# One decoder step: the sample stage's matmuls with 128-column stationary operands and eight moving columns, and the prompt indexer's units two per k-step

## The chip, the cores and the metric

The kernel runs on one core of one Trainium2 chip. The metric is the device time of one execution in microseconds (us); smaller is better. Engines are named as in the profile: PE is the matmul engine (PEld its loads of the stationary operand), DVE the vector engine, ACT the scalar engine, POOL GpSimd, SP the engine that here only issues transfers (SPq its queue). A record is one instruction of the trace; an fp32 matmul is two records, a transpose one.

## The reference, cut to what matters

One layer for a prompt (1024 tokens) and for eight samples of one token each, whose keys and values lie in a paged cache (8 samples x 4 pages x 128 keys). The change touches the indexer of the prompt (scores of every query against all keys, from which a top-k is kept) and the whole attention of the samples:

```python
def indexer_scores(q_idx, w_idx, k_idx):
    s = jnp.einsum('bthd,bsd->bths', q_idx, k_idx) * (IDX_DIM ** -0.5)
    return jnp.einsum('bths,bth->bts', jax.nn.relu(s), w_idx * (N_IDX_HEADS ** -0.5))
...
def dsa_sample(...):                      # 8 samples, past = 4 pages of 128
    k_idx_past = cache_idx_k[page_table].reshape(db, past, IDX_DIM)
    ...
    sc = indexer_scores(q_idx, w_idx, k_idx_all)
    _, idx = lax.top_k(sc, topk)          # topk = 128
    ...                                   # 8 heads x 64: softmax(q . k + bias) . v over the kept keys
```

Then follow the output projection, a cross-attention and an FFN of width 2816, all matmuls with weights streamed from memory.

## The kernel before, in words

Each engine has one program, written out by hand; the order on an engine is the order of its code, and the engines meet at semaphores. Along the time axis of the profiled execution: norm and set-up to 128 us; the input projection, 75 chunks (`in_chunk`, line 2131; 25 weight slots by three pieces of 344 columns) to 449 us; the sample stage on PE to 601 us; the prompt's attention to some 785 us; output projection, cross-attention and FFN to the end.

A chunk is 8 k-steps of three matmuls (`gemm`, line 2022). In chunks 16 to 25 one indexer unit stands behind each k-step: two matmuls of up to 512 columns on PE (lines 2128 and 2129), a relu on ACT (line 1070), a weighted sum into `sc` on DVE (lines 1489 and 1492); there are 80 units and two buffers at each step of the hand-over. When the last is in, DVE and ACT search a threshold bit by bit for the prompt's top-k. ACT's steps are placed between its other work by the table `BIT_STEPS`, which says behind which chunk how many stand. Masks follow (`masked`).

The sample stage on PE has these parts.
- Indexer (lines 2205 to 2226): for each of the 8 samples four transposes of cache pages, one score matmul of 8 x 512 (line 2219), a relu on ACT, and a `combine` matmul of 8 x 512 (line 2203) that weights the heads and places the sample's row. The sum goes to DVE for the top-k.
- Page loop (lines 2229 to 2243): for each of 32 pages of cached keys four transposes (`tr`, line 2020), a copy on ACT, and four matmuls into 64 rows with 128 moving columns (line 2241; `qbd` is the stationary operand and holds the 8 heads of one sample in 8 of 64 columns, zero elsewhere).
- Self logits (line 2247): 32 matmuls with one moving column.
- Mask and bias (2255, 2256), softmax on DVE and ACT, transposes of the probabilities.
- Values (lines 2263 and 2267): 33 matmuls into 64 x 512 that accumulate over all samples; then a copy, four transposes and copies by DVE into the layout of the next stage (`s_att`).

The transfers of cached pages are issued by SP, one page each: 32 of keys through four buffers (line 692, each waits until PE has transposed the page four before), 32 of values through four buffers of one sample each. Behind them, once `s_att` is set, SP issues the table `bt` of relative biases and then the prompt's values `v`, on which the prompt's attention waits (line 2295 `v_in`; the P.V matmuls are line 2303).

## Time and profile before

| | us |
|---|---|
| median of 3 runs | 1843.23 (1843.18 to 1850.88) |
| the profiled execution | 1848.77, its span 1847.0 |
| PE busy in it | 1678.3 (91%) |
| DVE, POOL, ACT busy | 1106.0, 787.1, 656.4 |
| chain that ended last, by engine | PE 81%, issue 5%, DVE 5%, ACT 4% |

The span runs from the first to the last instruction. The chain follows the work that ended last back through what released it. A granted clock of 1.00 is TensorE at 2.4 GHz, of 0.50 at 1.2 GHz.

### The profile page before, as it was taken

To read this page: it belongs to the slowest core of one execution; us is meant where nothing else is said; L and a number is where in the kernel's file an instruction comes from. 1 tells how busy PE (TensorE), PEld (TensorE's weight loads), DVE (VectorE), ACT (ScalarE), POOL (GpSimd) and SP (SyncE) were. 2 spreads that over 40 slices of the span, in tenths; PEclk is the share of its full clock that TensorE was granted. 3 is DMA by queue.
4 is the path that set the end of the run, shared out by engine and by line. 5 is a ranking of instruction groups with operands and counts; after the bars stand their busy time and mean duration, and the time that the engine had idled before them with its cause. 6 is when DMAs were issued, how large, how long until landed. Compare 5 with 4: busy or idle time off the path is not lost.

```text
span 1847.0 us, 27778 instructions
## 1 busy us (share of the span) xinstructions
PE 1678.3 (91%) x10191; PEld 1532.3 (83%) x10191; DVE 1106.0 (60%) x1818; ACT 656.4 (36%) x1436; POOL 787.1 (43%) x439
## 2 busy tenths in 40 slices
PE   5479999999898799968999789999999999999998
PEld 3379889997372578758898689999999999999998
DVE  0463689999964477655764774455455455455466
ACT  4334568582221565341333343132032032122123
POOL 0412124423997388528631124344344334434431
PEclk9689999999697799979997889999999999999999
DMA  7301122222253200224431011111111111111112
GB/s 256 103 18 41 46 58 67 58 76 78 66 163 91 69 1 1 66 84 114 126 110 40 2 45 58 47 48 45 48 54 37 57 47 41 52 46 47 47 39 97
DMA packets 150722, 119.61 MB, mean 65 GB/s; under 512 B 11108, under 2 KB 132188, under 8 KB 150322
## 3 DMA queue, kind: packets, MB, share of 16 engines
q1 hardware_dynamic: 140437, 111.15, 19.7%
q10 hardware_dynamic: 10157, 6.67, 1.2%
q8 instruction: 90, 1.47, 0.3%
q14 instruction: 38, 0.31, 0.1%
HBM read 102.46 MB, written 16.00 MB: 64 GB/s over the span
## 4 chain that ended last, share of the span: by engine, by line
PE 81%; issue 5%; DVE 5%; ACT 4%; POOL 2%; DMA 2%; SPq 1%; ACTq 0%; DVEq 0%; POOLq 0%
PE ps L2028 57%; PE ps L2020 5%; PE ps L2321 3%; PE ps L2303 3%; PE ps L2267 2%; POOL w_lo L772 1%; PE ps L2609 1%; PE ps L2241 1%; PE ps L2045 1%; PE ps L2128 1%; PE ps L2203 1%; PE ps L2219 1%; PE ps L2129 1%; POOL w_hi L770 1%; PE ps L2457 1%
## 5 line engine op out<-in xcount | busy, mean ns | idle before, releaser
L2028 PE MATMUL ps<-h_hi,w_hi 128*128 128x344 f32 (+3 forms) x1784 | 581.3, 326 | 25.6 <-POOL w_lo L772 10.6
L2028 PE MATMUL ps<-h_lo,w_hi 128*128 128x344 f32 (+3 forms) x1784 | 575.5, 323 | 0.0
L2028 PE MATMUL ps<-h_hi,w_lo 128*128 128x344 f32 (+3 forms) x1784 | 575.2, 322 | 0.0
L770 POOL TENSOR_SCALAR w_hi<-w_raw 128x1024 fp32r<-128x1024 f32 (+1 forms) x125 | 141.0, 1128 | 872.9 <-PE ps L2028 693.3
L2028 PEld LDWEIGHTS ps<-h_hi,w_hi 128*128 128x128 f32 (+1 forms) x1784 | 338.4, 190 | 33.8 <-DVE xT L1752 12.6
L2028 PEld LDWEIGHTS ps<-h_lo,w_hi 128*128 128x128 f32 (+1 forms) x1784 | 338.5, 190 | 2.6
L2028 PEld LDWEIGHTS ps<-h_hi,w_lo 128*128 128x128 f32 (+1 forms) x1784 | 338.6, 190 | 0.4
L772 POOL TENSOR_TENSOR w_lo<-w_raw,w_hi 128x1024 fp32r<-128x1024 f32 (+1 forms) x125 | 334.2, 2674 | 10.4
L1955 DVE TENSOR_TENSOR xT<-xT,ps 128x344 f32<-128x344 f32 x240 | 123.0, 513 | 152.7 <-PE ps L2028 152.1
L1936 DVE SCALAR_TENSOR_TENSOR up_conv<-up,fw,up_conv 128x1024 f32<-128x1024 f32 x44 | 61.2, 1391 | 205.7 <-ACT upl L1380 205.7
L2028 PE MATMUL ps<-g_hi,w_hi 128*128 128x344 f32 (+2 forms) x528 | 169.7, 321 | 3.2 <-DVE xT L1955 3.2
L2028 PE MATMUL ps<-g_lo,w_hi 128*128 128x344 f32 (+2 forms) x528 | 169.8, 322 | 0.0
L2028 PE MATMUL ps<-g_hi,w_lo 128*128 128x344 f32 (+2 forms) x528 | 169.7, 321 | 0.0
L816 POOL TENSOR_TENSOR conv_sum_p<-conv_sum_p,conv_product_p 128x1024 f32<-128x1024 f32 x58 | 136.9, 2360 | 4.8
L1389 ACT ACTIVATE g_hi<-up_conv 128x1032 fp32r<-128x1032 f32 x22 | 23.5, 1066 | 321.5 <-DVE up_conv L1946 316.2
L1377 ACT ACTIVATE up<-ps 128x344 f32<-128x344 f32 (+1 forms) x132 | 61.7, 468 | 203.0 <-PE ps L2028 104.8
L2028 PEld LDWEIGHTS ps<-g_hi,w_hi 128*128 128x128 f32 x528 | 99.9, 189 | 3.5 <-DVE xT L1955 3.5
L1577 DVE TENSOR_SCALAR_CACHE_REDUCE hits<-sc,th_cand,th_less 128x768 uint8<-128x768 f32 (+1 forms) x124 | 100.9, 870 | 1.1
L2028 PEld LDWEIGHTS ps<-g_hi,w_lo 128*128 128x128 f32 x528 | 99.9, 189 | 0.0
L2028 PEld LDWEIGHTS ps<-g_lo,w_hi 128*128 128x128 f32 x528 | 99.7, 189 | 0.0
L1635 DVE SCALAR_TENSOR_TENSOR ps<-u,cw,ps 128x512 f32<-128x512 f32 x116 | 87.4, 754 | 2.5
L1378 ACT ACTIVATE up_conv<-ps,fw 128x344 f32<-128x344 f32 (+1 forms) x132 | 85.9, 651 | 0.0
(365 smaller groups left out, 2731.9 us busy)
## 6 DMA issues: line engine op xcount, KB each, us to landing
w_raw<-in_w_up SPq DMA_DIRECT2D x44, 512.0 KB, 3.7
w_raw<-in_w_in SPq DMA_DIRECT2D x24, 512.0 KB, 3.6
w_raw<-in_w_o SPq DMA_DIRECT2D x24, 512.0 KB, 4.0
w_raw<-in_w_down SPq DMA_DIRECT2D x22, 512.0 KB, 3.7
s_k_page<-in_cache_k SPq DMA_DIRECT2D x32, 256.0 KB, 2.8
s_v_pages<-in_cache_v SPq DMA_DIRECT2D x32, 256.0 KB, 2.9
x_spill<-xT SPq DMA_DIRECT2D x1, 4128.0 KB, 12.5
x_tok<-in_x_prompt SPq DMA_DIRECT2D x2, 2048.0 KB
```

The lines of the kernel that those rows point to most:

```text
L770: pool.tensor_scalar(view(wh), view(wr), 1.0, 0.0, ALU.mult, ALU.add).then_inc(w_hi, 1)
L772: pool.tensor_tensor(view(wl), view(wr), view(wh).bitcast(F32), ALU.subtract).then_inc(w_lo, 1)
L816: self_.link(pool.tensor_tensor(yp[:, 0:w], yp[:, 0:w], yx[:, 0:w], ALU.add))
L1377: act.activation(e[:, 2 + t0:2 + t1], src, ACT.Copy)
L1378: ins = act.activation(y_[:, cols], src, ACT.Identity, scale=fw[:, 2, bass.ds(tile, 1)], bias=fw[:, 3, bass.ds(tile, 1)])
L1577: dve.tensor_scalar(hit(b), srow(b), col(cand, b), col(less, b), ALU.is_ge, ALU.add, accum_out=col(cnt, b)).then_inc(th_cnt, 1)
L1635: dve.scalar_tensor_tensor(out=acc if j else y[:, m, t0:t0 + 512], in0=u[:, m, j + t0:j + t0 + 512], scalar=cw[:, CT * j + m:CT * j + m + ...
L1936: dve.scalar_tensor_tensor(out=y_[:, 0:S], in0=e[:, 1:1 + S], scalar=w(1), in1=y_[:, 0:S], op0=ALU.mult, op1=ALU.add)
L1955: dve.tensor_tensor(xT[:, m, cols], xT[:, m, cols], ps[:, DOWN_BANKS[n % 5], 0:CH], ALU.add).then_inc(res_c, 1)
L2020: return pe.transpose(out, in_, ident[q:q + n, q:q + n])
L2028: mm = pe.matmul(out, view(w)[:, k, m0:m0 + m], x(k), start=(k == 0 and q == 0), stop=(k == ktiles - 1 and q == 2))
L2303: mm = pe.matmul(ps[:, 6 + b % 2, h * DH:(h + 1) * DH], pt[n % 2][:, k, :], v_[:, k, h * DH:(h + 1) * DH], start=(k == 0), stop=(k == b))
```

## The change

It does this:
- Two indexer units stand behind each k-step, so all 80 lie in chunks 16 to 20; ACT's search steps move from chunks 28 to 65 to chunks 22 to 59.
- Sample indexer: the transposed page is the stationary operand (64 x 128) and the sample's 8 query columns move, so that scores come out with keys on the partitions. One relu serves all 8 samples; DVE multiplies by weights (which a matmul with `ones` and a diagonal `wdiag` spreads over the partitions), reduces over heads, and five instructions on PE (`index_scores`) turn the result back. They stand in the page loop at page 4. The `combine` matmuls are gone.
- Page loop: the transposed page is stationary (128 x 128) and 8 columns of `qbd` move. Self logits, eight moving columns on a one-column stationary operand, stand before the loop; after it ACT copies the transposed logits and PE turns them with five transposes.
- Values: each sample and each of four column tiles has one matmul for its own key and four for its pages, 128-column stationary, 8 moving. Results are in the layout wanted; the copy and the four transposes at the end are gone.
- Transfers: six value buffers instead of four; `v` is issued in the page loop (behind page 11 and four waits), `bt` once the probabilities are transposed (`sp_t`).
- POOL's clearing of the two large operands is replaced by one of the small `qbd` at the start; one DVE copy moves to ACT; DVE's convolution taps are placed differently (`TAPS_SAMPLE`, `TAPS_IN`).

```diff
-BIT_STEPS = {28: 1, 29: 1, 30: 1, 31: 2, 33: 1, 34: 1, 36: 1, 37: 2, 39: 1, 40: 1, 41: 1, 42: 1, 43: 1}
-BIT_STEPS.update({x: 1 for x in (49, 50, 51, 52, 53, 54, 55, 56, 58, 59, 60, 61, 62, 63, 64, 65)})
+BIT_STEPS = {x: 1 for x in (22, 23, 24, 25, 26, 27, 28, 29, 30, 33, 34, 36, 37)}
+BIT_STEPS.update({x: 1 for x in (42, 45, 46, 47, 51, 52, 53, 54, 55, 56, 58, 59)})
+BIT_STEPS.update({31: 2, 43: 2, 49: 2})
 assert sum(BIT_STEPS.values()) == 31
 
 
 def idx_units_in(x):
 
-    n0 = KT * (x - IDX_FIRST)
-    return [n for n in range(n0, n0 + KT) if 0 <= n < len(IDX_UNITS)]
+    n0 = 2 * KT * (x - IDX_FIRST)
+    return [n for n in range(n0, n0 + 2 * KT) if 0 <= n < len(IDX_UNITS)]
...
-TAPS_SAMPLE, TAPS_IN = (32, 24, 20), (0, 0, 1, 1, 1, 1, 1, 1)
+TAPS_SAMPLE, TAPS_IN = (16, 4, 24), (1, 1, 1, 1, 1, 1, 2, 2)
...
         def v_pages(b):
             if b == 2:
                 sp.wait_ge(w_lo, SLOT_O + 1)
+            if b == 4:
+                sp.wait_ge(masked, 1)
+                sp.wait_ge(si_c, 1)
             for q in range(NPG):
-                sp.dma_start(vpg[b % 4][:, q, :], A["cache_v"][0, bass.ds(page(NPG * b + q), 1)].rearrange("a p h d -> p (a h d)")).then_inc(v4_in[b % 4], 16)
-
-        for r in range(2):
-            sp.wait_ge(kv_out[r], 64)
+                sp.dma_start(vpg[b % 6][:, q, :], A["cache_v"][0, bass.ds(page(NPG * b + q), 1)].rearrange("a p h d -> p (a h d)")).then_inc((v4_in + pages_in)[b], 16)
+
         for i in range(DB * NPG):
             if i >= 4:
                 sp.wait_ge(sk_t, i - 3)
             sp.dma_start(kpg[i % 4][:, :], A["cache_k"][0, bass.ds(page(i), 1)].rearrange("a p h d -> p (a h d)")).then_inc(k_in[i % 4], 16)
             if i == 3 * NPG - 1:
+                for r in range(2):
+                    sp.wait_ge(kv_out[r], 64)
                 sp.wait_ge(si_t, DB)
+                sp.wait_ge(masked, 1)
+                sp.dma_start(v_[:, :, :], o["v_prompt"][0, 0].rearrange("(t p) h d -> p t (h d)", p=P)).then_inc(v_in, 16)
             if i == 4 * NPG - 1:
-                sp.wait_ge(si_w, DB)
-            if i % NPG == NPG - 1 and i // NPG < 4:
+                sp.wait_ge(si_w, 1)
+            if i % NPG == NPG - 1 and i // NPG < 6:
                 v_pages(i // NPG)
-        for b in range(4, DB):
-            sp.wait_ge(sv_t, b - 3)
-            v_pages(b)
-
-        sp.wait_ge(s_att, 1)
+        sp.wait_ge(sp_t, 1)
         toeplitz = bass.AP(toep_d.tensor, P - 1, [[NH * 384 - 1, P], [384, NH], [1, 2 * P]])
         sp.dma_start(bt[:, :, :], toeplitz).then_inc(bt_in, 16)
-        for r in range(2):
-            sp.wait_ge(kv_out[r], 64)
-        sp.dma_start(v_[:, :, :], o["v_prompt"][0, 0].rearrange("(t p) h d -> p t (h d)", p=P)).then_inc(v_in, 16)
+        for b in range(6, DB):
+            sp.wait_ge(sv_t, b - 5)
+            v_pages(b)
         sp.wait_ge(qk, N_ITEMS)
...
+        act.wait_ge(si_s, DB + 1)
+        act.activation(srl[:, :, :].rearrange("p a h -> p (a h)"), ps[:, 2, 0:DB * NPG * NH], ACT.Relu, scale=DH ** -0.5).then_inc(si_r, 1)
...
+        act.wait_ge(sk_s, DB * NPG)
+        act.activation(slf[:, :], ps[0:1, 4, 256:320], ACT.Copy)
+        act.activation(slT[:, :], ps[:, 4, 0:256], ACT.Copy).then_inc(sl_c, 1)
...
+        def sample_scores():
+            dve.wait_ge(si_r, 1)
+            dve.tensor_tensor(rsw[:, :], rself[:, :], wT[:, :], ALU.mult).then_inc(si_d, 1)
+            dve.wait_ge(si_r, 2)
+            weights = ps[:, 3, 0:64].rearrange("p (b h) -> p b h", b=DB)
+            for q in range(NPG):
+                of = slice(q, DB * NPG, NPG)
+                ins = dve.tensor_tensor(sps[:, of, :], srl[:, of, :], weights, ALU.mult)
+            self_.link(ins)
+            dve.tensor_reduce(ssT[:, :, :].rearrange("p q b -> p b q"), sps[:, :, :].rearrange("p (b q) h -> p b q h", q=NPG), AX.X,
+                              ALU.add).then_inc(si_d, 1)
+
...
-                 after=lambda k: idx(units[k]) if k < len(units) else None).then_inc(g_done, 1)
-            for n in units[KT - 1:]:
+                 after=lambda k: [idx(n) for n in units[2 * k:2 * k + 2]]).then_inc(g_done, 1)
+            for n in units[2 * KT - 2:]:
...
-        def combine(n):
-            pe.wait_ge(si_r, n + 2)
-            pe.matmul(ps[0:DB, 6, :], wsel[:, n, :], rsm[n % 2][:, 0:PAST], start=(n == 0), stop=(n == DB - 1)).then_inc(si_w, 1)
-
+        pe.matmul(ps[:, 3, 0:64], ones[0:NH, :], wdiag[:, :, :].rearrange("k b h -> k (b h)"), start=True, stop=True)
         pe.wait_ge(si_c, 1)
         for b in range(DB):
-            mm = pe.matmul(ps[0:NH, 4, b:b + 1], qis[:, b, :], kws[0:DH, b:b + 1], start=True, stop=True)
+            mm = pe.matmul(ps[0:NH, 3, 64 + b:65 + b], qis[:, b, :], kws[0:DH, b:b + 1], start=True, stop=True)
         mm.then_inc(si_s, 1)
+        for b in range(DB + 1):
+            if b < DB:
+                pe.wait_ge(pages_in[b // 2], 16 * 2 * NPG)
+                if b >= 2:
+                    pe.wait_ge(si_c, b)
+                for q in range(NPG):
+                    mm = tr(ps[0:DH, b % 2, q * P:(q + 1) * P], kip[:, NPG * b + q, :])
+                mm.then_inc(si_t, 1)
+            if b >= 1:
+                n = b - 1
+                pe.wait_ge(si_c, n + 2)
+                for q in range(NPG):
+                    at = (NPG * n + q) * NH
+                    mm = pe.matmul(ps[:, 2, at:at + NH], kis[n % 2][:, q * P:(q + 1) * P], qis[:, n, :], start=True, stop=True)
+                mm.then_inc(si_s, 1)
+
+        def index_scores():
+            pe.wait_ge(si_d, 1)
+            pe.matmul(ps[0:DB, 7, 0:1], rsw[:, :], ones[0:NH, 0:1], start=True, stop=True)
+            pe.wait_ge(si_d, 2)
+            for q in range(NPG):
+                mm = tr(ps[0:DB, 6, q * P:(q + 1) * P], ssT[:, q, :])
+            mm.then_inc(si_w, 1)
+
+        pe.wait_ge(qbd_ok, 1)
         for b in range(DB):
-            pe.wait_ge(kip_in[b // 2], 16 * 2 * NPG)
-            if b >= 2:
-                pe.wait_ge(si_c, b)
-            for q in range(NPG):
-                mm = tr(ps[0:DH, b % 2, q * P:(q + 1) * P], kip[:, NPG * b + q, :])
-            mm.then_inc(si_t, 1)
-            pe.wait_ge(si_c, b + 2)
-            if b >= 2:
-                pe.wait_ge(si_r, b)
-            pe.matmul(ps[0:NH, 2 + b % 2, :], qis[:, b, :], kis[b % 2][:, :], start=True, stop=True).then_inc(si_s, 1)
-            if b == 1:
-                pe.wait_ge(si_r, 1)
-                for n in range(DB):
-                    pe.matmul(ps[0:DB, 7, 0:1], wsel[:, n, :], rself[:, n:n + 1], start=(n == 0), stop=(n == DB - 1))
-            if b >= 1:
-                combine(b - 1)
-        combine(DB - 1)
-
-        pe.wait_ge(qbd_ok, 1)
+            for m in range(CT):
+                pe.matmul(ps[0:1, 4, 256 + b * NH:256 + (b + 1) * NH], kT_[:, m, S + b:S + b + 1], qbd[:, m, b, :],
+                          start=(m == 0), stop=(m == CT - 1))
         for n in range(DB * NPG + 1):
+            if n == 4:
+                index_scores()
             if n < DB * NPG:
                 pe.wait_ge(k_in[n % 4], 16 * (n // 4 + 1))
-                if n >= 2:
-                    pe.wait_ge(sk_c, n - 1)
+                pe.wait_ge(sk_c, n - 1) if n >= 2 else pe.wait_ge(si_c, DB + 1)
                 for m in range(CT):
                     mm = tr(ps[:, n % 2, m * P:(m + 1) * P], kpg[n % 4][:, m * P:(m + 1) * P])
                 mm.then_inc(sk_t, 1)
             if n >= 1:
                 b, q = divmod(n - 1, NPG)
                 pe.wait_ge(sk_c, n)
+                at = q * 64 + b * NH
                 for m in range(CT):
-                    mm = pe.matmul(ps[0:64, 4, q * P:(q + 1) * P], qbd[:, m, b * 64:(b + 1) * 64], kpt[(n - 1) % 2][:, m, :],
-                                   start=(n == 1 and m == 0), stop=(n == DB * NPG and m == CT - 1))
+                    mm = pe.matmul(ps[:, 4, at:at + NH], kpt[(n - 1) % 2][:, m, :], qbd[:, m, b, :], start=(m == 0), stop=(m == CT - 1))
                 mm.then_inc(sk_s, 1)
 
-        for b in range(DB):
-            for m in range(CT):
-                mm = pe.matmul(ps[0:64, 3, 0:1], qbd[:, m, b * 64:(b + 1) * 64], kT_[:, m, S + b:S + b + 1],
-                               start=(b == 0 and m == 0), stop=(b == DB - 1 and m == CT - 1))
+        pe.wait_ge(sl_c, 1)
+        tr(ps[0:64, 3, 0:1], slf[:, :])
+        for q in range(NPG):
+            mm = tr(ps[0:64, 2, q * P:(q + 1) * P], slT[:, q * 64:(q + 1) * 64])
         mm.then_inc(sl_t, 1)
...
-        pe.matmul(ps[0:64, 2, :], pdT[:, :], ksm[:, 1, :], start=True, stop=False)
         for b in range(DB):
-            pe.wait_ge(v4_in[b % 4], 64 * (b // 4 + 1))
-            for q in range(NPG):
-                mm = pe.matmul(ps[0:64, 2, :], spT[:, (b * NPG + q) * 64:(b * NPG + q + 1) * 64], vpg[b % 4][:, q, :],
-                               start=False, stop=(b == DB - 1 and q == NPG - 1))
+            pe.wait_ge((v4_in + pages_in)[b], 64 if b < 4 else 16 * 2 * NPG + 64)
+            for m in range(CT):
+                out, cols = ps[:, 7, 256 + (m * DB + b) * NH:256 + (m * DB + b + 1) * NH], slice(m * P, (m + 1) * P)
+                pe.matmul(out, ksm[:, 1, cols], pdT[:, b * NH:(b + 1) * NH], start=True, stop=False)
+                for q in range(NPG):
+                    mm = pe.matmul(out, vpg[b % 6][:, q, cols], spT[:, q * 64 + b * NH:q * 64 + (b + 1) * NH], start=False, stop=(q == NPG - 1))
             mm.then_inc(sv_t, 1)
-        pe.wait_ge(sl_c, 1)
-        for m in range(CT):
-            mm = tr(ps[:, 7, 256 + m * 64:256 + (m + 1) * 64], adds[:, m * P:(m + 1) * P])
-        mm.then_inc(sv_t, 1)
```

On PE in the page loop, before the change: rows of one page each, transposes of `s_k_page` (line 2020), then the logits (line 2241) of the page before, out of the transposed copy `s_kT`.

```order
L2020 MATMUL ps<-ident,s_k_page_193 128x128 [waits sk_c,k_in2]
L2020 MATMUL ps<-ident,s_k_page_193 128x128 x3
L2241 MATMUL ps<-s_kT_181,s_q_heads 64x128 [waits sk_c]
L2241 MATMUL ps<-s_kT_181,s_q_heads 64x128 x3
L2020 MATMUL ps<-ident,s_k_page_194 128x128 [waits sk_c,k_in3]
L2020 MATMUL ps<-ident,s_k_page_194 128x128 x3
L2241 MATMUL ps<-s_kT_180,s_q_heads 64x128 [waits sk_c]
L2241 MATMUL ps<-s_kT_180,s_q_heads 64x128 x3
```


The same place after the change, pages 2 to 4, with `index_scores` between them (its lines are 2242 and the transposes of `s_scores_T`).

```order
L2038 MATMUL ps<-ident,s_k_page_198 128x128 [waits sk_c,k_in2]
L2038 MATMUL ps<-ident,s_k_page_198 128x128 x3
L2267 MATMUL ps<-s_q_heads,s_kT_185 128x8 [waits sk_c]
L2267 MATMUL ps<-s_q_heads,s_kT_185 128x8 x3
L2038 MATMUL ps<-ident,s_k_page_199 128x128 [waits sk_c,k_in3]
L2038 MATMUL ps<-ident,s_k_page_199 128x128 x3
L2267 MATMUL ps<-s_q_heads,s_kT_184 128x8 [waits sk_c]
L2267 MATMUL ps<-s_q_heads,s_kT_184 128x8 x3
L2242 MATMUL ps<-ones,s_self_weighted 8x1 [waits si_d]
L2038 MATMUL ps<-ident,s_scores_T 8x128 [waits si_d]
L2038 MATMUL ps<-ident,s_scores_T 8x128 x3
L2038 MATMUL ps<-ident,s_k_page_196 128x128 [waits sk_c,k_in0]
```


Each page keeps its four transposes and its four matmuls (eight records); their output is 128 x 8 in place of 64 x 128, and five instructions were put in once.

On PE at the first values, before the change: the transposed probabilities, the own key's matmul, then the pages of `s_v_pages`.

```order
L2020 MATMUL ps<-ident,s_self_prob 8x64
L2263 MATMUL ps<-ksm,s_self_probT 64x512 [waits sp_c]
L2267 MATMUL ps<-s_v_pages_195,s_probsT 64x512 [waits v4_in0]
L2267 MATMUL ps<-s_v_pages_195,s_probsT 64x512 x3
L2267 MATMUL ps<-s_v_pages_196,s_probsT 64x512 [waits v4_in1]
L2267 MATMUL ps<-s_v_pages_196,s_probsT 64x512 x3
```


The same place after the change.

```order
L2038 MATMUL ps<-ident,s_self_prob 8x64
L2292 MATMUL ps<-s_self_probT,ksm 128x8 [waits v4_in0,sp_c]
L2294 MATMUL ps<-s_probsT,s_v_pages_200 128x8 x4
L2292 MATMUL ps<-s_self_probT,ksm 128x8
L2294 MATMUL ps<-s_probsT,s_v_pages_200 128x8 x4
L2292 MATMUL ps<-s_self_probT,ksm 128x8
L2294 MATMUL ps<-s_probsT,s_v_pages_200 128x8 x4
```


A sample that had four matmuls of 512 columns (one more served all samples) has twenty of eight columns, and the group with its own wait (`v4_in`) is one sample in both.

## Rows read from the trace of the kernel before

**Rows 1.** Windows on PE: start and end us, length, busy us (records), granted clock, DMA share, GB/s.
```profile
171.00:250.00 79.00, 73.75 (x419) 1.00 0.16 45
450.00:456.00 6.00, 4.54 (x46) 1.00 0.49 160
460.00:487.00 27.00, 23.60 (x41) 0.50 0.02 8
526.00:548.00 22.00, 22.00 (x167) 1.00 0.50 150
553.00:567.00 14.00, 7.69 (x30) 0.50 0.00 1
613.00:618.00 5.00, 5.00 (x23) 0.50 0.00 2
...
967.00:969.00 2.00, 2.00 (x20) 1.00 0.23 63
974.00:980.00 6.00, 6.00 (x30) 0.50 0.00 0
```

**Rows 2.** The page: the granted TensorE clock in 40 slices, and the chain's engines.
```profile
PEclk9689999999697799979997889999999999999999
...
PE 81%; issue 5%; DVE 5%; ACT 4%; POOL 2%; DMA 2%; SPq 1%; ACTq 0%; DVEq 0%; POOLq 0%
```

**Rows 3.** Chain of waits, 444 to 492 us: start us, us, engine, output, line, records.
```profile
by line: PE ps L2203 27.9%; PE ps L2219 27.6%; PE ps L2020 18.0%; PE ps L2028 10.5%; ACT s_idxT L1108 10.0%; issue 1.6%; PE ps L2207 1.1%; PE ps L2223 1.0%; PE ps L2241 0.8%; ACT qx L958 0.7%; ACTq L1091 0.7%; ACT kws L1093 0.5%
...
443.93 5.05 PE ps L2028 x32
...
450.11 0.54 PE ps L2207 x16
...
468.43 1.87 PE ps L2219 x2
470.30 1.80 PE ps L2203 x2
472.10 1.00 PE ps L2020 x4
```

**Rows 4.** Chain of waits, 489 to 613 us, the same columns.
```profile
489.83 1.90 PE ps L2020 x8
491.73 1.90 PE ps L2241 x8
...
535.30 1.02 PE ps L2241 x8
536.32 0.59 PE ps L2020 x4
...
550.03 4.49 PE ps L2247 x64
...
565.54 1.96 PE ps L2263 x2
567.50 30.44 PE ps L2267 x64
...
601.03 11.01 DMA v<-out_v_prompt
```

**Rows 5.** Chain of waits, 944 to 982 us, at the cross-attention's sample values.
```profile
966.33 4.42 PE ps L2457 x32
...
973.72 6.92 PE ps L2457 x32
```

**Rows 6.** DVE's groups of line 1492 and 1489, 171 to 252 us.
```profile
L1492 DVE SCALAR_TENSOR_TENSOR sc<-rr,wj,sc 128x512 f32<-128x512 f32 (+1 forms) x70 | 52.9, 777 | 19.0 <-ACT rr L1070 18.5
...
L1489 DVE TENSOR_SCALAR sc<-rr,wj 128x512 f32<-128x512 f32 (+3 forms) x10 | 4.3, 438 | 8.7 <-ACT rr L1070 8.7
```

**Rows 7.** SP's queue in order of time: start us, us, line, transfer, count.
```profile
507.33 3.60 SPq L685 DMA_DIRECT2D s_v_pages<-in_cache_v  x4
511.70 3.63 SPq L692 DMA_DIRECT2D s_k_page<-in_cache_k  x4
```

**Rows 8.** DVE in order of time: start us, us, line, operation, [idle before <- releaser].
```profile
606.19 0.29 DVE L1717 CUSTOM_DVE_ANT_0 logits<-ps,bt 128x128 f32<-128x128 f32 x1 [5.68 <-DMA bt<-toep_d]
```

More of the change, by code:

```diff
@@ L248 @@
 ITEMS = [(b, h) for b in range(NB) for h in range(NH)]
-N_ITEMS, N_LATE, N_PAGES, N_SV = len(ITEMS), sum(1 for b, _ in ITEMS if b >= 4), DB * NPG, DB + 1
+N_ITEMS, N_LATE, N_PAGES, N_SV = len(ITEMS), sum(1 for b, _ in ITEMS if b >= 4), DB * NPG, DB
 def build(nc, a, o):
@@ L440, in build @@
     qis = rc.take("qis", [64, DB, NH])
-    wsel = rc.take("wsel", [NH, DB, DB])
+    wT = rc.take("s_w_T", [NH, DB])
+    wdiag = rc.take("s_w_diag", [NH, DB, NH])
     rself = rc.take("s_relu_self", [NH, DB])
+    rsw = rc.take("s_self_weighted", [NH, DB])
+    qbd = rc.take("s_q_heads", [P, CT, DB, NH])
     r = rh.again()
@@ L449, in build @@
     kis = [r.take(f"s_idxT{i}", [DH, PAST]) for i in range(2)]
-    rsm = [r.take(f"s_relu{i}", [NH, KEYS]) for i in range(2)]
-    assert kis_at + 8 * S <= r.at - rh.start
+    srl = r.take("s_relu", [P, DB * NPG, NH])
+    sps = r.take("s_products", [P, DB * NPG, NH])
+    ssT = r.take("s_scores_T", [P, NPG, DB])
+    r = rh.again(CT * 4 * T)
     ssc = r.take("s_scores", [DB, KEYS])
@@ L455, in build @@
     kpt = [r.take(f"s_kT{i}", [P, CT, P]) for i in range(2)]
-    qbd = r.take("s_q_heads", [P, CT, DB * 64])
-    spT = r.take("s_probsT", [P, DB * (NPG * 64 + NH)])
+    slT = r.take("s_logits_T", [P, NPG * 64])
+    slf = r.take("s_logits_self", [1, 64])
+    r = rh.again(CT * 4 * T + 2 * NH * 2 * P * 4)
+    spT = r.take("s_probsT", [P, NPG * 64])
     pd = r.take("s_self_prob", [64, 8])
@@ L468, in build @@
            r.take("s_v_pages1", [P, NPG, DA])]
-    vpg += [rw.again(4096).take("s_v_pages2", [P, NPG, DA]), rh.again(kis_at).take("s_v_pages3", [P, NPG, DA])]
+    vpg += [rw.again(4096).take("s_v_pages2", [P, NPG, DA]), rh.again(kis_at).take("s_v_pages3", [P, NPG, DA]),
+            rxz.again(lg_at).take("s_v_pages4", [P, NPG, DA]), r.take("s_v_pages5", [P, NPG, DA])]
+    assert kis_at + 8 * S <= CT * 4 * T
     r = rxz.again(sc_at)
@@ L554, in build @@
     block = ctx.enter_context(nc.Block())
-    kip_in = [sem(f"kip_in{i}") for i in range(4)]
+    pages_in = [sem(f"pages_in{i}") for i in range(4)]
     srb_in, srb_ok, qbd_ok = sem("srb_in"), sem("srb_ok"), sem("qbd_ok")
@@ L560, in build @@
     wsel_ok, qbd_z = sem("wsel_ok"), sem("qbd_z")
-    si_t, si_c, si_s, si_r, si_w = (sem("si_" + x) for x in "tcsrw")
+    si_t, si_c, si_s, si_r, si_d, si_w = (sem("si_" + x) for x in "tcsrdw")
     smask, sk_t, sk_c, sk_s, sl_c, sl_t, sb_t, sb_c = (sem(x) for x in ("smask", "sk_t", "sk_c", "sk_s", "sl_c", "sl_t", "sb_t", "sb_c"))
@@ L1049, in _ @@
                     act.wait_ge(in_c, 15)
-                    act.wait_ge(wsel_ok, 1)
-                    flat = wsel[:, :, :].rearrange("h b c -> h (b c)")
-                    act.activation(flat[:, 0:64:9], kw[64:72, S:T], ACT.Copy, scale=R8).then_inc(wsel_ok, 1)
+                    act.activation(wT[:, :], kw[64:72, S:T], ACT.Copy, scale=R8).then_inc(wsel_ok, 1)
             elif kind == "ki":
@@ L1094, in _ @@
         act.wait_ge(si_s, 1)
-        act.activation(rself[:, :], ps[0:NH, 4, 0:DB], ACT.Relu, scale=DH ** -0.5).then_inc(si_r, 1)
-        for b in range(DB + 1):
-            if b == 4:
+        act.wait_ge(si_t, 1)
+        act.activation(rself[:, :], ps[0:NH, 3, 64:64 + DB], ACT.Relu, scale=DH ** -0.5).then_inc(si_r, 1)
+        for b in range(DB):
+            act.wait_ge(si_t, b + 1)
+            if b >= 2:
+                act.wait_ge(si_s, b)
+            act.activation(kis[b % 2][:, :], ps[0:DH, b % 2, :], ACT.Copy).then_inc(si_c, 1)
+            if b == 3:
                 act.wait_ge(in_c, 3 * NIN)
@@ L2452, in sample_values @@
         def sample_values(b):
-            pe.wait_ge(v4_in[b % 4], 64 * (DB // 4) + 16 * (b // 4 + 1))
+            pe.wait_ge(v4_in[b % 4], 64 + 16 * (b // 4 + 1))
             for m in range(2):
```

44 lines of the change are left out of this document (16 added, 28 removed).

## The prediction

> **What bounds the kernel now.** I read the page first: on the chain that ended last PE holds 81% of the span, and its granted clock is not steady, with a 6 where the sample stage lies [rows 2]. So the question for each part is how long PE's own instructions take, at which clock, and whether PE waits for anything. The windows on PE answer for the clock: full in the input projection, full in the first microseconds of the sample stage, half in the rest of its indexer, full again late in the page loop, half around the softmax and at the start of the prompt's attention [rows 1]. The chain of waits then gives prices. In the sample stage PE follows PE nearly everywhere [rows 3, 4], so a shorter PE there shortens the program. The exception is its end: the prompt's P.V waits until 612.04 for a load of `v` issued at 601.03 [rows 4].
>
> **The price that decides.** The change turns nearly all matmuls of the sample stage into one form: 128 stationary columns, few moving. The trace before has this form once in length, at the cross-attention's sample values (128 x 4, 128 x 128 stationary): the first 32 records take 4.42 us, the next 32 take 6.92 us, 0.216 us each [rows 5]. The windows say why: 20 records in 2.00 us at clock 1.00, so 0.100 us each, and later 30 in 6.00 us at 0.50 with PE busy all the time [rows 1]. The clock fell while PE ran such records without a pause. By contrast the 512-column stream of the values before runs 64 records in 30.44 us, started out of the half-clock stretch around the softmax [rows 4, 1]; 0.476 us each. I take it that a stream with few moving columns doesn't hold the upper level, nor lift TensorE out of the lower one, however busy the engine reads. Page loop and values are then priced at 0.216 us a record, with 0.100 as the other bound.
>
> **Part by part.**
>
> Sample indexer. Before, from 450.11 to 489.83: 39.7 us, at half clock some 5.3 us a sample (1.00 transposes, some 0.6 waiting for ACT's copy, 1.87 and 1.80 the two 512-column matmuls) [rows 3, 4]. ACT's copy holds 10.0% of a chain of 48 us over 8 samples, hence the 0.6. After, a sample is four transposes and eight records, and the copy is hidden by the next sample's transposes. At full clock 0.59 + 0.80 = 1.4, at half 1.00 + 1.73 = 2.73 (the transposes at full clock from the page loop's 0.59). The clock held to about 457 before [rows 1], so I give four samples the first price and four the second: 16.5, plus 0.54 for the self scores, 0.2 for the weights' matmul and 1.2 for the two copies at the ends: 18.5. Gain **-21**. Bounds: all at full clock 13.1 (-27), all at half 23.8 (-16).
>
> `index_scores`: five instructions, once, at the price of four transposes at half clock and one more: **+1.2**; DVE's products come well before page 4, since its multiply and reduce are a few small operations (bound +4 if PE waits).
>
> Self logits: 64 records, 4.49 us [rows 4], with one stationary column in place of 64. I keep the price, moved ahead of the loop: **0** (bound -3).
>
> Page loop. Before, 489.83 to 550.03: 60.2 us. Its first pages ran at half clock (eight transposes 1.90, eight records 1.90), the later at full (0.59 and 1.02) [rows 4, 1]. What lifted the clock there was 128 moving columns in every record. After, eight records of a page have 8, the transposes alone keep 128, and the loop begins behind an indexer and self logits that are sparser than before. So a page costs 0.95 + 8 x 0.216 = 2.68 us, 32 pages 85.8: **+25.6**. SP issues a page of keys and one of values in two turns of 3.6 us per four pages, 4.37 us from turn to turn [rows 7], so 1.09 a page: with 2.2 a page it stays under 2.68, and its new waits (`masked`, `kv_out`, `si_t`) are past by page 11. Bounds for the loop: -7 (clock full, SP binding, worked out under the rivals) and +30 (with 4 for a stall at the SP waits).
>
> Behind the loop: a copy of the logits on ACT and five transposes that did not exist, on the path since softmax needs them: 1.25 for the transposes at half clock and 0.6 to 1 for the copies: **+2** (0 to 4). The softmax itself is untouched.
>
> Values, from the transposes' end at 565.54 to the prompt's first P.V at 612.04: 46.5 us, of which 1.96 + 30.44 are values, 3.1 the copy, transposes and copies, 11.01 the wait for `v` [rows 4]. After: 160 matmuls, 320 records, 320 x 0.216 = 69.1; 1.5 for the copies into `s_att`, half of the 3.1, since DVE still makes them; and about 3 from the first Q.K to the first P.V. That head was hidden by the load of `v`; DVE's first bias addition, which waited 5.68 us for `bt`, came at 606.19 [rows 8], so 5.85 from there to P.V is its upper bound and 0.5 its lower. Sum 73.6: **+27**. In it the early load of `v` is a gain of 8 that the longer stream swallows. Bounds: 0.200 a record (from the window) +22, 0.100 a record -10.
>
> Input projection. PE: a chunk without units is 24 records at 5.05/32 us: 3.8 us [rows 3]. The ten chunks with units are 73.75 us busy of 79.00 [rows 1], so 80 units cost 36 and the five denser chunks 19 + 36 = 55 on PE. DVE needs 52.9 + 4.3 = 57.2 for the same units [rows 6]: it becomes the slower of the two by 2. The other five chunks run bare, 19: 76 in place of 79, less what the hand-over costs. **0** (-5 to +8). The search that starts some 18 us earlier, the smaller POOL clearing and the moved taps lie beside PE's matmuls and end nothing.
>
> Sum: -21 + 1.2 + 25.6 + 2 + 27 = +35. Against the profiled execution's 1848.8 that is 1883.6. It stood 5.5 over the median of 1843.2, so I forecast **1878** for the median (1866 to 1896 for this case alone, from the bounds of the values, the stall and the dense chunks).
>
> The Trainium skill speaks here ("TensorE: Matmul & The Clock Gate", section "LDWEIGHTS (loading the stationary operand)"): the load takes its column count over 1.2, in ns, whatever the clock. By that, an estimate, 128 columns are 107 ns, which agrees with the 0.100 at clock 1.00 [rows 1] and not with the 0.216 measured at 0.50 [rows 5]; the sum by it is that of the first rival.
>
> **The rivals.**
>
> *Flat load price (faster).* A record of this form costs about 0.100 us at either clock, and the second half of [rows 5] was slow for a reason of its own, such as another wait. Then the indexer is 8 x (1.00 + 0.80) + 1.9 = 16.3 (-23), the loop 32 x (0.95 + 0.80) = 56 (-4), the values 32 + 4.5 = 36.5 (-10): with +3.2 in all -34, so 1809. A clock that stays at 1.00 throughout gives much the same: -27, -7, -10 and +3, 1802. For them speaks that the form ran at 0.100 at first; against, that PE was busy 6.00 of 6.00 us at half clock. It decides if a record of the values costs under some 0.11 us. Chance 0.10, time 1802 to 1815. That flat price is the rule of the skill's section named above.
>
> *The loop keeps the clock, the values lose it.* The 32 x 4 transposes have 128 moving columns and run beside little else; the page loop before did climb to 1.00 [rows 1]. Then SP sets the pace: 57 pages (32 keys, 24 values, one for `v`) less 8 ahead of the loop, at 1.09: 53.4, and some 57 with the waits: -3 instead of +25.6, so 1849. Against it: at full clock the records of 8 columns are the same that lost the clock in [rows 5]. Chance 0.12, 1838 to 1860.
>
> *DVE starves PE behind the dense units.* Before, DVE waited 19.0 + 8.7 us for ACT's relu within 79 us [rows 6], and two buffers lie at each step. If each unit still loses a part of that, 8 to 14 us come on top: 1886 to 1892. Chance 0.08.
>
> My forecast keeps 0.70. Below 1842 lie the flat-price cases and the lower edge of the second, 0.13; above 1898 some 0.05 of the first: the range is **1842 to 1898**. Half a per cent is 9.2 us, about what a measurement of this kernel can tell from no change. Faster by over that: 0.10. Within it (1834 to 1852): 0.08, most of the second rival. Slower: 0.82.
>
> **What the profile after would show.** Values: 320 records in 60 to 70 us, with windows at 0.50 throughout; a page of the loop at about 2.7 us, PE following PE. The sample indexer in 17 to 20 us. `v` landed long before P.V. In chunks 16 to 20 a DVE almost without idle time and PE with some. Wrong if the clock in the page loop or the values reads 1.00, if pages follow at some 1.8 us with PE waiting for SP's transfers, or if the values' records take near 0.1 us.

## The result and the profile after

The changed kernel takes 1897.0 us (median of 4, 1893.7 to 1899.8) against 1843.2 us: ratio 1.028, 95% interval 1.025 to 1.032. It is slower by 2.8%, at the upper end of the range forecast (1842 to 1898): 1 us within it, with one of the four executions above it.

The page of the changed kernel: granted clock in 40 slices.

```profile
PEclk9689999998555599988998989999999999999999
```

Where one 6 stood [rows 2] there are now four 5s in a row: from slice 10 to 13, some 190 us, TensorE is at its lower level (0.50, 1.2 GHz).

When the stages start is read from the lines of PE. Columns of the changed kernel's rows: line, output and operands, records, duration min/median/max in ns, first and last start in us, forms.

```profile
L2146 PE MATMUL ps<-ki_hi,qi_split x80: 221/412/796, 172.8 to 237.0; 128*128 128x512 f32 x48, 128*128 128x384 f32 x16, 128*128 128x128 f32 x8, 128*128 128x256 f32 x8
L2219 PE MATMUL ps<-s_w_diag,ones x2: 270/294/319, 460.0 to 460.2; 8*128 8x64 f32 x2
L2251 PE MATMUL ps<-s_q_heads,kT x64: 169/172/173, 481.9 to 483.5; 128*1 128x8 f32 x64
L2267 PE MATMUL ps<-s_q_heads,s_kT x256: 221/361/380, 485.4 to 566.3; 128*128 128x8 f32 x128
L2292 PE MATMUL ps<-s_self_probT,ksm x64: 357/367/378, 579.9 to 652.2; 8*128 8x8 f32 x64
L2294 PE MATMUL ps<-s_probsT,s_v_pages x256: 361/361/382, 580.4 to 654.0; 128*128 128x8 f32 x128
L2325 PE MATMUL ps<-v,probsT x576: 222/275/444, 659.2 to 834.0; 128*128 128x64 f32 x192
```

From them and [rows 3, 4] the difference of the two spans, 1895.0 less 1847.0, comes apart (the first unit before is the first record of line 2128; the last logits end 0.36 us behind their start):

| stage | before | after | difference | forecast |
|---|---|---|---|---|
| up to the first prompt indexer unit | 169.8 | 172.8 | +3.0 | 0 |
| from there to the sample stage | 280.3 | 287.2 | +6.9 | 0 |
| sample indexer | 39.7 | 21.9 | -17.8 | -21 |
| self logits, page loop, `index_scores` | 64.7 | 84.7 | +20.0 | +26.8 |
| behind the loop to the first value | 11.0 | 13.3 | +2.3 | +2 |
| values to the first P.V | 46.5 | 79.3 | +32.8 | +27 |
| the rest | 1234.9 | 1235.8 | +0.9 | 0 |
| sum | | | +48.1 | +35 |

The first row can't be put down to the change: in the kernels below, which begin the same way, the first unit starts anywhere from 168.7 to 173.2. In the last row the prompt's attention is 3.7 us longer and what follows it 2.7 shorter; there, too, executions of the same code differ by more.

PE's windows of the changed kernel (columns as in [rows 1]):

```profile
450.00:460.00 10.00, 9.45 (x61) 1.00 0.00 0
460.00:470.00 10.00, 9.57 (x63) 0.66 0.67 193
484.00:500.00 16.00, 16.00 (x81) 0.50 0.54 155
500.00:520.00 20.00, 17.03 (x84) 0.50 0.88 310
540.00:560.00 20.00, 20.00 (x99) 0.50 0.43 123
580.00:600.00 20.00, 20.00 (x87) 0.50 0.34 105
620.00:640.00 20.00, 20.00 (x88) 0.50 0.00 1
```

The clock falls in the indexer and doesn't come back in the page loop nor in the values. From 500 to 520 PE waits once, 3.0 us, for pages of keys (DMA share 0.88); in the other later windows it is busy 100%, and from 520 on the loop runs without a wait and still at 0.50. That is the forecast's main step.

One tile of the values in order of time, changed kernel (the record that is repeated 32 times):

```profile
599.02 1.88 PE L2294 MATMUL ps<-s_probsT,s_v_pages 128*128 128x8 f32 x8
600.82 0.59 PE L2292 MATMUL ps<-s_self_probT,ksm 8*128 8x8 f32 x2
601.34 1.88 PE L2294 MATMUL ps<-s_probsT,s_v_pages 128*128 128x8 f32 x8
```

From 599.02 to 601.34 are 2.32 us for ten records, 0.232 each; 32 tiles are 74.3.

### The profile page after: what moved, and what is told of

It reads as the page before. It is cut to its first block, busy times and chain, and to the rows that moved or that the text cites. A ratio compares the mean times of both kernels' runs of the same rounds, so it can differ in the third digit from the quotient of the medians.

```text
span 1895.0 us, 28321 instructions
## 1 busy us (share of the span) xinstructions
PE 1735.4 (92%) x10470; PEld 1637.8 (86%) x10470; DVE 1102.6 (58%) x1824; ACT 650.5 (34%) x1428; POOL 781.5 (41%) x437
## 4 chain that ended last, share of the span: by engine, by line
PE 55%; issue 4%; DVE 2%; POOL 2%; ACT 1%; DMA 1%; DVEq 0%; POOLq 0%; ACTq 0%
PE ps L2046 42%; PE ps L2343 3%; PE ps L2038 3%; PE ps L2325 3%; PE ps L2631 1%; POOL w_lo L783 1%; PE ps L2479 1%; POOL w_hi L781 1%; DMA w_raw<-in_w_o 1%; PE ps L2362 0%; DVE c_h L1802 0%; PE ps L2445 0%; PE ps L2378 0%; PE ps L2470 0%; PE ps L2423 0%
```

## The experiments

Each kernel ran with runs of the kernel before on the same chip, and its ratio is to those; "changed" stands for the changed kernel (1.028). E1 to E3 undo one part each; with a part go the placings that it needs (E1: the search's steps, E2: the number of value buffers).

**E1, one indexer unit per k-step.**

```diff
-                 after=lambda k: [idx(n) for n in units[2 * k:2 * k + 2]]).then_inc(g_done, 1)
+                 after=lambda k: idx(units[k]) if k < len(units) else None).then_inc(g_done, 1)
...
-    n0 = 2 * KT * (x - IDX_FIRST)
+    n0 = KT * (x - IDX_FIRST)
```

> The changed kernel with one indexer unit behind each k-step again, in chunks 16 to 25, and the search's steps back at their old chunks; all else as changed. Theory A (the two units per k-step hold PE up by ACT's relu and DVE's sum, as the denser chunks show +10 us of which 2.6 come back later): 7 to 8 us faster than the changed kernel's 1897, about 1889. Rival (the later part of the stage needs the earlier search, so the time comes back as a wait for the masks): no change, 1897, or slower.

Measured: 1883.4, ratio 1.020 (1.016 to 1.024). About 15 us come off where 7 to 8 were expected. The trace has 11 of them in two parts: from the first unit to the sample stage 279.7 in place of 287.2 (as expected), and 3.6 us in the sample indexer, which was not touched: its 18.3 in place of 21.9 go with the clock. PE's windows of this kernel, whose stage begins at 452.5:

```profile
452.00:460.00 8.00, 7.11 (x67) 1.00 0.54 167
460.00:462.00 2.00, 2.00 (x11) 0.53 0.77 225
```

The upper level lasts for its first 8 us here, for the first 3 in the changed kernel (0.66 over ten). So the dense units and the earlier search together cost 7.5, and 3.6 hang on the moment at which the clock falls. That moment goes with the units (or the search, which moves with them): the stage takes 18.3 to 18.7 us in each of the kernels below with one unit per k-step and 21.6 to 22.0 in each with two (a wait of 2.2 us for ACT's copies, which the old page loop brings, taken off). Why it does is open. The last 3 us lie behind the prompt's attention, where E1 changes nothing and executions differ by as much. Nothing waited for the later masks.

**E2, the values in their old form.** Zero-padded probabilities, 512 columns moving, the copy and the transposes at the end; five value buffers.

```diff
-                pe.matmul(out, ksm[:, 1, cols], pdT[:, b * NH:(b + 1) * NH], start=True, stop=False)
...
+                mm = pe.matmul(ps[0:64, 2, :], spT[:, (b * NPG + q) * 64:(b * NPG + q + 1) * 64], vpg[b % 5][:, q, :],
```

> The changed kernel with the values stage in its old form: 64 rows out, the page's 512 columns moving, probabilities padded with zeros, copy and transposes at the end; five value buffers; v and bt loaded early as changed. Theory A (a record with 128 stationary and 8 moving columns costs 0.23 us at the lower clock level, and its stream holds TensorE at that level; a wide stream doesn't): values from 74.4 us to 32 to 36, plus 3 for copies, the kernel 36 to 40 us faster than the changed one, 1857 to 1861. Rival B (the stage is at the lower level whatever it runs, since it comes out of the softmax's idle time): 64 records at 0.86 us are 55, so 16 to 19 us faster, 1878 to 1881.

Measured: 1851.3, ratio 1.003 (1.001 to 1.005): 47 us come back, more than theory A's 36 to 40. From the first value to the first P.V are 37.0 us in place of 79.3. PE's windows of this kernel, at the start of its values:

```profile
568.00:579.00 11.00, 5.78 (x15) 0.50 0.08 13
580.00:584.00 4.00, 4.00 (x6) 0.55 0.42 145
584.00:588.00 4.00, 4.00 (x10) 1.00 0.22 63
```

It enters the stage at 0.50 like the changed kernel (first record at 577.7) and is at 1.00 some 6 us later. The 64 records of the pages are busy for 29.7 us. Rival B is out: what runs in the stage decides, not the idle time ahead of it.

**E3, the page loop in its old form.** Padded `qbd`, 128 columns moving, self logits behind.

```diff
-                    mm = pe.matmul(ps[:, 4, at:at + NH], kpt[(n - 1) % 2][:, m, :], qbd[:, m, b, :], start=(m == 0), stop=(m == CT - 1))
+                    mm = pe.matmul(ps[0:64, 4, q * P:(q + 1) * P], qbd[:, m, b * 64:(b + 1) * 64], kpt[(n - 1) % 2][:, m, :],
```

> The changed kernel with the page loop in its old form (64 rows out, 128 moving columns, zero-padded stationary operand, self logits behind the loop, no transposes of the logits). Theory A (8 moving columns keep the loop at the lower clock level): the loop climbs to the upper level again, 60 to 62 us plus 4.5 self logits, instead of 82.8 plus 1.8 plus 2 for the transposes: 19 to 22 us faster than the changed kernel, 1875 to 1878. Rival (the shorter, sparser indexer ahead of it keeps the loop low): 32 pages at 2.85 us, 91, so 6 us or more slower, 1903.

Measured: 1884.6, ratio 1.019 (1.016 to 1.022): 17 us by the ratios, 12 in the traces from the start of the sample stage to the first value (119.9 to 108.1), less than theory A's 19 to 22; the rival is out. The rows of this kernel say why, a group of PE in the loop and two windows:

```profile
L2034 PE MATMUL ps<-ident,s_k_page 128*128 128x128 f32 x120 | 21.3, 304 | 11.8 <-DMA s_k_page<-in_cache_k 11.8
...
500.00:510.00 10.00, 6.49 (x48) 1.00 0.96 320
510.00:520.00 10.00, 5.72 (x32) 0.66 0.88 315
```

The loop does come to 1.00, and then PE waits 11.8 us for pages of keys (5.2 in the kernel before): the DMA engines are 96% and 88% busy, and the changed order has `v` and eight more value pages in the same stretch. In PE's wait the clock falls once more.

**E4, wide matmuls added in the values.** Each of 32 tiles gets one more.

```diff
+                mm = pe.matmul(ps[0:64, 2, :], ident[:, 0:64], vpg[b % 6][:, 0, :], start=True, stop=True)
```

> The changed kernel with work added: behind each of the 32 tiles of the values one more fp32 matmul (2 records, 512 moving columns, out of a page that is there, into a bank that nobody reads). Theory A (the clock sets the price of the short records): the wide matmuls lift the granted clock to 1.00; a tile is 10 records at 0.10 plus 2 at 0.43, 1.86 us, 32 tiles some 60 to 66 us instead of 74.4, the kernel 8 to 14 us faster than the changed one in spite of the added work, 1883 to 1889. Rival C (the price belongs to the form, its load of 128 columns or its accumulation, at any clock): 2.33 plus 0.86 per tile, 102 us, 1925; and if the clock stays at 0.50 in spite of them: 2.33 plus 1.71, 129 us, 1952.

Measured: 1955.3, ratio 1.059. Theory A's expectation was wrong: the clock stayed down. PE's window of this kernel in the middle of the values:

```profile
600.00:650.00 50.00, 50.00 (x142) 0.50 0.09 26
```

The stage took 133 us, the 129 of the last case. So one wide matmul among ten short records does not lift TensorE, and the price at 1.00 was still not seen in this stage. E6 and E7 were made for that.

**E6, a burst ahead of the values,** and **E7, the burst and four wide matmuls behind each tile.**

```diff
+        for _ in range(10):
+            pe.matmul(ps[0:64, 2, :], ident[:, 0:64], vpg[0][:, 0, :], start=True, stop=True)
...
+                for _ in range(4):
+                    mm = pe.matmul(ps[0:64, 2, :], ident[:, 0:64], vpg[b % 6][:, 0, :], start=True, stop=True)
```

The second part of the diff is E7's alone.

> The changed kernel with ten fp32 matmuls added directly ahead of the values (20 records, 512 moving columns each, into a bank nobody reads). Theory A (the clock sets the price): the clock rises to 1.00 within the burst, as it did 3 to 6 us into the old values; the first short records after it cost 0.10 us at 1.00, then, some 3 to 5 us on, the clock falls and the rest cost 0.23 again: the short records end some 5 us sooner after their start than the 74.4 of the changed kernel. Rival C (the price belongs to the form): 0.23 from the first, 74.4 us whatever the clock shows.

> As the run before, and four more such matmuls (8 records) behind each tile of the values, so that more than three quarters of the stage's time is wide streaming. Theory A: the clock stays at 1.00 throughout; a tile is 10 short records at 0.10 and 8 wide ones at 0.43, 4.4 us, 32 tiles 141 us. If the clock falls in spite of it: 2.33 plus 6.9, 295 us. Rival C with the clock at 1.00: 2.33 plus 3.4, 184 us.

Measured: E6 1920.4 (one run), E7 1994.6 (one run). PE in order of time, E6:

```profile
576.48 10.31 PE L2290 MATMUL ps<-s_v_pages,ident 128*64 128x512 f32 x20 [0.57 <-ACT s_self_probT L1135]
586.71 0.38 PE L2295 MATMUL ps<-s_self_probT,ksm 8*128 8x8 f32 x2
587.03 1.06 PE L2297 MATMUL ps<-s_probsT,s_v_pages 128*128 128x8 f32 x8
588.02 0.38 PE L2295 MATMUL ps<-s_self_probT,ksm 8*128 8x8 f32 x2
588.33 1.06 PE L2297 MATMUL ps<-s_probsT,s_v_pages 128*128 128x8 f32 x8
589.32 0.38 PE L2295 MATMUL ps<-s_self_probT,ksm 8*128 8x8 f32 x2
589.63 1.76 PE L2297 MATMUL ps<-s_probsT,s_v_pages 128*128 128x8 f32 x8
591.32 0.59 PE L2295 MATMUL ps<-s_self_probT,ksm 8*128 8x8 f32 x2
591.84 1.88 PE L2297 MATMUL ps<-s_probsT,s_v_pages 128*128 128x8 f32 x8
```

This is the case in nine lines. The first two tiles behind the burst take 1.31 and 1.30 us, in the third the clock falls, and from the fourth on a tile is 2.33 as in the changed kernel. All of them take 72.2 us, 2 less than there and not the 5 expected. Same instructions, same operands: the clock sets the price, and the short records themselves lose it within 4 us. E7's windows and a tile of it:

```profile
620.00:700.00 80.00, 80.00 (x300) 1.00 0.05 14
...
644.18 0.38 PE L2295 MATMUL ps<-s_self_probT,ksm 8*128 8x8 f32 x2
644.49 1.06 PE L2297 MATMUL ps<-s_probsT,s_v_pages 128*128 128x8 f32 x8
645.48 3.65 PE L2299 MATMUL ps<-s_v_pages,ident 128*64 128x512 f32 x8
```

With the clock held, the ten short records take 1.30 us (644.18 to 645.48) in every tile. Rival C is out; the stage takes 153 us where theory A had 141. Most of it is the price: 0.130 is more than the 0.100 that the forecast took for the upper level from records with four moving columns [rows 1, 5]. Even there the new values would be, as an estimate, 32 x 1.30 = 42 us, against 29.7 for the old form.

**E5, what is left when the three parts are undone** (E1 to E3 together; the new sample indexer, the early loads and the moved taps stay), and **E5b, the same with `v` and the fifth sample's pages issued behind the loop.** The diff is E5b against E5.

```diff
             if i == 3 * NPG - 1:
-                for r in range(2):
-                    sp.wait_ge(kv_out[r], 64)
                 sp.wait_ge(si_t, DB)
-                sp.wait_ge(masked, 1)
-                sp.dma_start(v_[:, :, :], o["v_prompt"][0, 0].rearrange("(t p) h d -> p t (h d)", p=P)).then_inc(v_in, 16)
...
+        sp.dma_start(v_[:, :, :], o["v_prompt"][0, 0].rearrange("(t p) h d -> p t (h d)", p=P)).then_inc(v_in, 16)
+        v_pages(4)
         sp.wait_ge(sp_t, 1)
```

> The changed kernel with the three parts undone that cost time in the runs so far (two units per k-step, the 8-column page loop, the 8-column values): what is left of the change is the new sample indexer and the early loads of v and bt. The undone parts gave 15, 47 and 14 us each against the same kernel before; if they add, 1897 less 76 is 1821, faster than before by 1.2%. Theory A, from the stages: indexer 18 to 22 and the load of v 8 to 9 us, less 6 to 7 that the load of v and of more value pages costs the faster loop (it waited 11.8 us for pages of keys): 1821 to 1826. Rival (the gains overlap, since the shorter indexer only makes PE wait for SP's pages): 1835 or more.

> As the run before, but v and the fifth sample's value pages are issued behind the page loop, where PE is at the mask and the softmax. Theory A (in the faster loop the transfers of v and of pages compete with the pages of keys): the loop is 60 to 62 us instead of 67, v still lands before its use: 5 to 7 us faster than the run before, 1815 to 1820. Rival (the loop waits for SP's issue of pages and not for what else is moved): no difference, or slower, if v comes too late.

Measured: E5 1835.4, ratio 0.993 (0.991 to 0.996); its runs lie between 1826.9 and 1839.5, so its median sides with the rival and its profiled execution (1826.9) with theory A. The stages tell more: from the first unit to the first P.V it takes 423.4 us against 442.3 in the kernel before, a gain of 18.9 where theory A had 20 to 25, so the gains don't vanish in waits for pages (8.3 us in place of 5.2). What both left out is the prompt's attention, 176.9 from the first to the last P.V in place of 171.1, with the changed kernel's taps in it (see E10). E5b 1824.9, ratio 0.988 (0.985 to 0.991): 10 us less than E5 by the medians where 5 to 7 were expected, though not down to the 1815 to 1820 that were built on E5's sum. In the loop of E5b, PE's wait for pages of keys is 2.6 us, against 8.3 in E5:

```profile
L2041 PE MATMUL ps<-ident,s_k_page 128*128 128x128 f32 x120 | 20.8, 299 | 2.6 <-DMA s_k_page<-in_cache_k 2.6
```

The loop is 60 us from the first to the last page's logits, 67 in E5; `v` lands while PE is at the mask, and its 11 us at the end [rows 4] are gone.

**E8, the two units of a k-step apart,** and **E9, the same in E5b with the early search.**

```diff
-                if after and k < ktiles - 1:
-                    after(k)
+                    if after and k < ktiles - 1 and q > 0:
+                        after(k, q - 1)
```

> The changed kernel with the two indexer units of a k-step placed apart, one behind its second matmul and one behind its third, instead of both behind the third. Theory A (the dense chunks are held by the hand-over, PE to ACT to DVE and back through two buffers, and not by DVE's throughput, whose busy time of 53 us lies under the stretch's 64.3): spread units let part of the round trip pass under a matmul, and the stretch from the first to the last unit shrinks to 57 to 61 us. Rival (DVE's or ACT's own time sets it, or every unit costs one round trip wherever it stands): 64 us again.

> The version with the new sample indexer, the old page loop and values and v issued behind the loop (1825), now with the units two per k-step, placed apart as in the run before, and the search's steps at their early places. Theory A: if the spread units bring the five dense chunks to 58 us, the input projection ends 2 to 5 us later to 2 us sooner than with one unit per k-step; nothing later waits for the masks: 1823 to 1831. Rival (the earlier search frees DVE and ACT for later work, which pays even at equal chunks): 1815 to 1820.

Measured: E8 1898.7 (one run); first to last unit 64.5 us, no change, so theory A's way out doesn't work. E9 1829.0, ratio 0.989 (0.987 to 0.991), the same as E5b within the intervals. Its trace has the cost of the dense units as before (7.8 us up to the sample stage, 3.2 in the sample indexer), and 8 us less in later stages, most of it behind the prompt's attention; what gives them back is open. The pace of the dense chunks in the changed kernel, lines in order of time (a k-step is 1.48 us):

```profile
206.27 1.15 DVE L1495 SCALAR_TENSOR_TENSOR sc<-rr,wj,sc 128x512 f32<-128x512 f32 x2 [0.33 <-ACT rr L1077]
...
207.12 0.87 ACT L1077 ACTIVATE rr<-ps 128x512 f32<-128x512 f32 x2 [0.61 <-PE ps L2147]
...
207.75 1.15 DVE L1495 SCALAR_TENSOR_TENSOR sc<-rr,wj,sc 128x512 f32<-128x512 f32 x2 [0.33 <-ACT rr L1077]
```

DVE waits 0.33 for ACT and ACT 0.61 for PE. It looks like a ring through two buffers, but no run widened the buffers, so that reading is argued and not shown. Nor is this pace what the forecast missed: the 39 steps between 40 k-steps at 1.48 are 57.7 us, its 57. Most of the rest of the 64.3 lies at two places: 2.1 us where PE transposes keys between two k-steps, and 3.5 us here (single lines of the changed kernel):

```profile
195.40 4.92 DVE L1495 SCALAR_TENSOR_TENSOR sc<-rr,wj,sc 128x512 f32<-128x512 f32 x4 [0.46 <-ACT rr L1077]
197.15 2.37 POOL L783 TENSOR_TENSOR w_lo<-w_raw,w_hi 128x1024 fp32r<-128x1024 f32 x1
200.74 0.80 PE L2146 MATMUL ps<-ki_hi,qi_split 128*128 128x512 f32 x1 [2.20 <-ACT rr L1077]
202.00:204.00 2.00, 2.00 (x8) 0.53 0.24 70
```

While POOL splits weights (195.5 to 199.5), four of DVE's sums take 4.92 us, where two take 1.15 above. ACT waits for DVE and PE for ACT, 2.2 us; behind that wait the clock falls, and the next k-step takes 2.31 us. The kernel before has such stretches too (DVE's longest sum is 2.74 us there), but its clock stays at 1.00. The five chunks without units add the second half: they take 25.5 us where the forecast had 19.

```profile
255.22 1.04 ACT L1031 ACTIVATE signs<-sc,th_low 128x896 bf16<-128x896 int16 x1
256.99 1.07 ACT L1010 ACTIVATE ks<-ps 128x512 f32<-128x512 f32 x2
257.63 0.27 PE L2038 MATMUL ps<-ident,kT 128*8 128x128 f32 x1 [2.29 <-ACT ks L1010]
260.00:262.00 2.00, 2.00 (x9) 0.52 0.52 144
```

ACT works on the search (line 1031), which runs earlier now, and copies PE's transposed keys (line 1010) only behind it; PE waits 2.3 us, and again the clock falls behind the wait. E8 and E9 have both places as well. No run moved the search without the units, so how the 7.5 us divide between them is not shown.

**E10, E5b with the convolution's taps moved out of the prompt's attention,** and **E11, E10 with three wide matmuls where PE waits for the softmax.** E10 leaves 32 of 124 taps in the attention; the kernel before has 48 there, the changed kernel 80.

```diff
-TAPS_SAMPLE, TAPS_IN = (16, 4, 24), (1, 1, 1, 1, 1, 1, 2, 2)
+TAPS_SAMPLE, TAPS_IN = (16, 36, 40), (0, 0, 0, 0, 1, 1, 1, 1)
```

> The 1825 version with the convolution's taps on DVE moved out of the prompt's attention into its idle time of the sample stage (31.8 us idle ahead of the softmax, 14.8 at the values): 92 of 124 in the sample stage instead of 44. Theory A (the prompt's attention, 171.1 us from the first to the last P.V before and 174.9 in this version, is held by DVE, which has more taps in it): it falls to 166 to 171 and the kernel by 4 to 8 us, 1817 to 1821. Rival (the attention follows PE and ACT, taps lie beside them): no change.

> The run before with three fp32 matmuls (6 records of 512 columns, bank nobody reads) put where PE waits 6 us for the softmax. Theory A (TensorE drops to the lower level in the softmax's idle time and comes back only some 6 us into the wide values): the filling keeps or lifts the clock, the values' first 6 us run at 1.00, 2 to 4 us faster than the run before. Rival (the filling ends later than the softmax and its cost eats it): no change or 1 to 2 us slower.

Measured: E10 1819.6, ratio 0.984 (0.982 to 0.986), E11 1821.0, 0.986 (0.984 to 0.987). The P.V lines of E5b and E10:

```profile
L2326 PE MATMUL ps<-v,probsT x576: 221/275/444, 585.2 to 760.1; 128*128 128x64 f32 x192
L2326 PE MATMUL ps<-v,probsT x576: 222/275/422, 587.7 to 758.6; 128*128 128x64 f32 x192
```

174.9 us become 170.9, as expected of DVE's taps (the eleven executions with the changed kernel's taps lie between 172.9 and 176.9). E11 gains 1 us in its stage (the clock is 0.89 while the filling runs, and 0.83 at the first values, not 1.00) and nothing that the runs can tell. E10 has the lowest median of the study, 1.6% below the kernel before; E11's interval overlaps with its.

## Why the prediction was right

The forecast was slower by 1.9%, 1878; it is slower by 2.8%. Point by point:

- **The clock and the price.** Right, and shown: the few-column stream loses the upper level within 4 us (E6), the page loop doesn't regain it, the values run at 0.50 to their end. E2 and E3 return the old forms and the clock rises again. The price of a record in the values was taken as 0.216, from records with four moving columns, and is 0.232 with eight, which makes 5 of the 13 us by which the sum of +35 fell short of the traces' +48.
- **Page loop.** Right in kind, 7 us too dear: a page takes 2.56 us in place of 2.68 (a record there costs some 0.20, 487.97 to 489.54 for eight), self logits with a one-column stationary operand 1.6 in place of the 4.5 kept. The pages of keys cost PE one wait of 3.0 us, within the 4 that the bound allowed.
- **Sample indexer.** -17.8 for -21: the clock fell some 3 us after the stage began, not 7. E1, with nothing of that stage changed, has it at 18.3, close to the forecast's 18.5.
- **Input projection.** The term put at 0 is the one mis-sized: +6.9 (7.5 by E1). The ten chunks took 90.5 us, 65.0 and 25.5, where the working had 57 and 19 (the kernel before: 80.3; 2.6 of the difference come back in later chunks). The pace of the dense chunks was as forecast. Left out were PE's transposes of keys, which the bare chunks have too, the wait of 2.2 us behind DVE's slow sums, and the one of 2.3 us behind the search, each with a stretch at the lower clock after it: "lie beside PE's matmuls and end nothing" was wrong of the search. The third rival had part of the mechanism and its price, 8 to 14, not its chance.
- **Behind the loop, `v`.** +2.3 as forecast, and P.V begins 5 us behind the last value, with no wait for `v`.
- **The rivals.** The flat price is out (E6, E7). The clock that stays up in the loop is out. The flat price was taken as 0.100; 0.130 is what the values have at the upper level, so that even the kindest case would have lost to the old values' records, 42 us to 29.7.
- **The taps,** of which the forecast said the same: those of DVE that moved into the prompt's attention lengthen it by 3.7 us (171.1 from the first to the last P.V before, 174.8 after); with fewer taps there E10 is at 170.9.
- **The size.** That 1897 falls within the range is in part luck: the page loop's 7 us too many offset the input projection's 6.9, and the measured time lies above the 1866 to 1896 given for the forecast's own case. Those two ends don't follow from the bounds that the working names for them (values -5, stall +4, dense chunks -5 to +8), which give 1868 to 1890.

The Trainium skill ("TensorE: Matmul & The Clock Gate", section "LDWEIGHTS (loading the stationary operand)") gives a load's time by its columns alone, without a word on the clock. The traces don't agree with one price at both levels. The same instruction stream took 0.131 us a record at clock 1.00 and 0.233 at 0.50 (E6), and the rows of the loads themselves (minimum/median/maximum in ns), the changed kernel at 0.50 and then E7 at 1.00, show it too:

```profile
L2294 PEld LDWEIGHTS ps<-s_probsT,s_v_pages x256: 287/333/333, 580.4 to 654.0; 128*128 128x128 f32 x128
L2297 PEld LDWEIGHTS ps<-s_probsT,s_v_pages x256: 186/192/193, 585.9 to 738.0; 128*128 128x128 f32 x128
```

## What to carry to other kernels

A matmul that has fewer moving columns is not cheaper in proportion (here 0.232 us with eight columns against 0.46 with 512): read a record's time at the clock that such a stream leaves, not at the clock of the stage it replaces. Padding with zeros so that 512 columns move can be the faster form (29.7 us against 74.4 for the same values). Keep from a change the parts that take time out of the chain (here the sample indexer's dropped combine matmuls, and a load issued under other work), and place an early load where the DMA engines are free. When work moves to an earlier place on an engine that looks idle, look for the copies that another engine waits for behind it.
